# VectorE's work in an FFN chunk spread out and reordered, and the gate rows spread by two rounded products

**Profiler page.** One profiled execution on the slowest core, in us unless ns is written; L12 is line 12 of the kernel. 1 busy time (PEld: TensorE's weight loads), 2 busy tenths in 40 slices (PEclk: granted clock), 3 DMA queues, 4 the chain that ended last, 5 costly groups with the idle time before them and its releaser, 6 DMA issues.

```text
span 1052.8 us, 17121 instructions
## 1 busy us (share of the span) xinstructions
PE 1012.4 (96%) x6905; PEld 896.1 (85%) x6905; DVE 884.8 (84%) x1381; ACT 431.5 (41%) x601; POOL 126.5 (12%) x196
## 2 busy tenths in 40 slices
PE   3999999999999999999999999999999999999997
PEld 2899998987875799999999999999787559999995
DVE  6999999978988899999979998997897678766665
ACT  0556433322463444444344643342237244443342
POOL 1015504003000000000000390310300000000000
PEclk9899999989999999999989999999998999999999
DMA  9999999852363689998957995997235247654641
GB/s 344 356 332 346 322 320 333 279 152 80 120 220 121 240 290 329 319 347 315 320 205 251 324 339 178 337 331 217 80 87 174 81 141 267 234 197 166 237 161 40
DMA packets 183882, 250.85 MB, mean 238 GB/s; under 512 B 21676, under 2 KB 131568, under 8 KB 183804
## 3 DMA queue, kind: packets, MB, share of 16 engines
q1 hardware_dynamic: 183804, 249.77, 69.7%
HBM read 248.70 MB, written 1.05 MB: 237 GB/s over the span
## 4 chain that ended last, share of the span: by engine, by line
PE 77%; DVE 12%; DMA 6%; issue 2%; ACT 2%; SPq 1%; POOL 0%; POOLq 0%; DVEq 0%; ACTq 0%
PE PS L676 11%; PE PS L675 11%; PE PS L674 10%; PE PS L797 9%; PE PS L698 5%; PE PS L701 5%; PE PS L702 5%; DMA arena<-in_ada_w_dram 4%; PE PS L882 3%; PE PS L1023 3%; PE PS L804 2%; DVE acc L1132 2%; DVE w_in_lo L1203 2%; DMA xn<-in_ada_w_dram 1%; PE PS L585 1%
## 5 line engine op out<-in xcount | busy, mean ns | idle before, releaser
L674 PE MATMUL PS<-u_hi,w_in_hi 128*128 128x256 f32 x1280 | 352.1, 275 | 0.0
L675 PE MATMUL PS<-u_lo,w_in_hi 128*128 128x256 f32 x1280 | 352.0, 275 | 0.0
L676 PE MATMUL PS<-u_hi,w_in_lo 128*128 128x256 f32 x1280 | 352.0, 275 | 0.0
L674 PEld LDWEIGHTS PS<-u_hi,w_in_hi 128*128 128x128 f32 x1280 | 245.6, 192 | 1.2
L675 PEld LDWEIGHTS PS<-u_lo,w_in_hi 128*128 128x128 f32 x1280 | 245.6, 192 | 1.0
L676 PEld LDWEIGHTS PS<-u_hi,w_in_lo 128*128 128x128 f32 x1280 | 245.8, 192 | 0.0
L1203 DVE TENSOR_TENSOR w_in_lo<-w_in_ring,w_in_hi 128x2048 fp32r<-128x2048 f32 x88 | 201.3, 2294 | 21.8 <-ACT w_in_hi L1789 21.8
L1789 ACT ACTIVATE w_in_hi<-w_in_ring 128x2048 fp32r<-128x2048 f32 x88 | 167.5, 1907 | 6.5 <-DMA w_in_ring<-in_ffn_w_dram 6.4
L1782 ACT ACTIVATE arena<-PS 128x256 f32<-128x256 f32 x88 | 33.7, 384 | 245.1 <-PE PS L676 233.9
L698 PE MATMUL PS<-w_out_hi,h_parts 128*128 128x512 f32 x320 | 127.0, 397 | 3.8 <-DVE h_parts L1197 3.8
L1800 ACT ACTIVATE w_out_hi<-w_out_ring 128x1024 fp32r<-128x1024 f32 x80 | 80.3, 1050 | 118.5 <-PE PS L702 118.5
(11 more groups left out here) (343 smaller groups left out, 1368.4 us busy)
## 6 DMA issues: line engine op xcount, KB each, us to landing
w_in_ring<-in_ffn_w_dram SPq DMA_DIRECT2D x88, 1024.0 KB, 7.8
arena<-in_ada_w_dram SPq DMA_DIRECT2D x30, 2048.0 KB, 8.2
w_out_ring<-in_ffn_w_dram SPq DMA_DIRECT2D x44, 1024.0 KB, 7.0
w_in_ring<-in_w_in_dram SPq DMA_DIRECT2D x6, 1024.0 KB, 7.1
w_in_ring<-in_w_in_dram SPq DMA_DIRECT2D x10, 512.0 KB, 5.6
w_out_ring<-in_w_out_dram SPq DMA_DIRECT2D x4, 1024.0 KB, 6.5
w_in_ring<-in_w_in_dram SPq DMA_DIRECT2D x2, 2048.0 KB, 8.8
w_in_ring<-in_w_out_dram SPq DMA_DIRECT2D x4, 1024.0 KB, 6.8
```

Source lines behind the costliest of these rows:

```text
L674: pe.matmul(y, hi, u_moving(u_hi, kt), start=(i == 0), stop=False)
L675: pe.matmul(y, hi, u_moving(u_lo, kt), start=False, stop=False)
L676: mm = pe.matmul(y, lo[:, kt, half, :], u_moving(u_hi, kt), start=False, stop=(i == KT - 1))
```

**Starting point.**

| | before |
|---|---|
| time, median of 3 | 1049.12 us (1047.61 to 1053.38) |
| time of the profiled execution | 1054.62 us |
| its span | 1052.8 us |
| mean granted TensorE clock, share of full | 0.982 |
| PE busy | 1012.4 us (96%) |
| DVE busy | 884.8 us (84%) |
| ACT busy | 431.5 us (41%) |
| DMA | 250.85 MB, mean 238 GB/s |
| chain that ended last: PE, DVE, DMA | 77%, 12%, 6% |

**Computes.**

```python
cs = silu(c)
for l in range(2):
    mod = (cs @ ada_w[l] + ada_b[l]).reshape(1, 3, 3, 1024)      # shift, scale, gate of 3 parts
    shift, scale, gate = mod[:, :, 0, None], mod[:, :, 1, None], mod[:, :, 2, None]
    u = x * (1 + scale[:, 0]) + shift[:, 0]
    y = (silu(u @ w13a) * (u @ w13g)) @ w2                       # FFN
    x = layer_norm(ALPHA * x + 0.5 * gate[:, 0] * y)
    ...                                                          # mixer, then a second FFN
```

**Patch.**

1. `spread_gate`: ScalarE makes a rounded copy of `acc` (`gate_high`, into `acc_2`), VectorE makes what is left (`gate_low`, in place), and TensorE does two fp32r matmuls in place of one fp32 matmul. `gate_low` stands on VectorE between the product of tile 0 (`h`) and the low output weight of tile 1. `copy_gate` now reads PSUM in the paired order.
2. In chunks 1 to 9 of each FFN the high part of `h` is made by ScalarE (`h_high`) in place of VectorE.
3. In these chunks VectorE's order is: low output weight 0, `h` 0, (gate), low output weight 1, low `h` 0, half of low input weight 0, `h` 1, the other half, low `h` 1, the tables of the mixer, 3 steps of the `ada_w` block, low input weight 1, the other 5 steps. Before, it was both low output weights, then all of `h` 0, low input weight 0, all of `h` 1, low input weight 1, the 8 steps, the tables.
4. In the last chunk of the first FFN each low output weight stands right before its tile. The loads of the mixer's parameters go out at chunk 9 in place of 7. Waits count the steps anew.

```diff
+        gate_hi, gate_lo = over("gate_hi", "acc_2", [P, AW]), over("gate_lo", "acc", [P, AW])
...
+        def acc_steps(n):
+
+            return 8 * n + sum(gate_of(k) is not None for k in range(n))
+
+        def gate_hi_free(n):
+
+            return max([0] + [SUMMED[k] for k in range(n) if ACC_AT.get(k, 0) == 1])
...
             def spread_gate(n):
 
-                pe.wait_ge(sem("acc_step"), n * 8 + 8)
-                pe.wait_ge(sem("gate_ready"), gate_of(n))
+                pe.wait_ge(sem("acc_step"), acc_steps(n + 1))
+                pe.wait_ge(sem("gate_step"), 2 * gate_of(n) + 1)
                 if n:
                     pe.wait_ge(sem("prm_ready"), 1 if n < ADA[1, 0][0] else 2)
-                pe.matmul(PS[:, 7, :], ones[:, :], acc[:, :], start=True, stop=True).then_inc(sem("ada_summed"), 1)
+                pe.matmul(paired(PS[:, 7, :]), ones[:, :].bitcast(F32R), moving_pairs(gate_hi[:, :]), start=True, stop=False)
+                pe.matmul(paired(PS[:, 7, :]), ones[:, :].bitcast(F32R), moving_pairs(gate_lo[:, :]), start=False, stop=True
+                          ).then_inc(sem("ada_summed"), 1)
 
             def first_in(l, f):
 
...
+                if ACC_AT.get(n, 0) == 1 and ts[0] == 0:
+                    v.wait_ge(sem("ada_summed"), max(SUMMED[k] for k in range(n) if gate_of(k) is not None))
...
+            def gate_low(n):
+
+                v.wait_ge(sem("gate_step"), 2 * gate_of(n) + 1)
+                v.tensor_tensor(gate_lo[:, :], acc[:, :], gate_hi[:, :].bitcast(F32), ALU.subtract).then_inc(sem("acc_step"), 1)
...
                                 ).then_inc(sem("h_step"), 1)
+                if 2 <= tile % 22 < 20:
+                    return
                 v.wait_ge(sem("h_step"), tile * 2 + (2 * ft + 1))
                 v.tensor_copy(parts[:, 2 + ft, :], ring[:, ft, :]).then_inc(sem("h_step"), 1)
+                h_low(ft, tile, ring, parts)
+
+            def h_low(ft, tile, ring=h_ring, parts=h_parts):
+
                 v.wait_ge(sem("h_step"), tile * 2 + (2 * ft + 2))
                 v.tensor_tensor(parts[:, ft, :], ring[:, ft, :], parts[:, 2 + ft, :].bitcast(F32), ALU.subtract
                                 ).then_inc(sem("h_done"), 1)
+
+            def w_in_low_half(slot, ft, tile, half):
+
+                kts = slice(4 * half, 4 * half + 4)
+                v.wait_ge(sem("w_in_high"), tile + 1)
+                ins = v.tensor_tensor(w_in_tile(w_in_lo, slot, ft)[:, kts], w_in_tile(w_in_ring, slot, ft)[:, kts],
+                                      w_in_hi[ft][:, kts, :, :].bitcast(F32), ALU.subtract)
+                if half == 1:
+                    ins.then_inc(sem("w_in_split"), 1)
 
             def w_in_low(slot, ft, tile):
 
@@ -1208,25 +1241,41 @@
                 v.tensor_tensor(w_out_lo[slot][:, ft, :], w_out_ring[slot][:, ft, :], (w_out_hi_last if tile % 22 >= 20 else w_out_hi)[ft][:, :].bitcast(F32), ALU.subtract
                                 ).then_inc(sem("w_out_split"), 1)
 
-            def ffn_chunk(l, f, c):
+            def ffn_chunk(l, f, c, tables=None):
 
                 slot = ff_group(f, c) % 2
                 tile = ff_tile(l, f, c)
-                by_tile = c == 0
-                for ft in range(0 if by_tile else 2):
-                    w_out_low(slot, ft, tile + ft)
-                for ft in range(2):
-                    if by_tile:
+                n = ADA[l, f].get(c)
+                loaded = None if n is None else n + 1 if n < 10 else n - 1
+                if c in (0, CHUNKS - 1):
+                    for ft in range(2):
                         w_out_low(slot, ft, tile + ft)
-                    ffn_tile(ft, tile)
-                    if c != CHUNKS - 1 and not by_tile:
-                        w_in_low(1 - slot, ft, tile + (2 + ft))
-                if by_tile:
-                    for ft in range(2):
-                        w_in_low(1 - slot, ft, tile + (2 + ft))
-                if c in ADA[l, f]:
-                    n = ADA[l, f][c]
-                    ada_block(n, ada_w_sb, "ada_loaded", n + 1 if n < 10 else n - 1)
+                        ffn_tile(ft, tile)
+                    if c == 0:
+                        for ft in range(2):
+                            w_in_low(1 - slot, ft, tile + (2 + ft))
+                    if tables is not None:
+                        tables()
+                    if n is not None:
+                        ada_block(n, ada_w_sb, "ada_loaded", loaded)
+                    return
+                w_out_low(slot, 0, tile)
+                ffn_tile(0, tile)
+                if c - 1 in ADA[l, f] and gate_of(ADA[l, f][c - 1]) is not None:
+                    gate_low(ADA[l, f][c - 1])
+                w_out_low(slot, 1, tile + 1)
+                h_low(0, tile)
+                w_in_low_half(1 - slot, 0, tile + 2, 0)
+                ffn_tile(1, tile)
+                w_in_low_half(1 - slot, 0, tile + 2, 1)
+                h_low(1, tile)
+                if tables is not None:
+                    tables()
+                if n is not None:
+                    ada_block(n, ada_w_sb, "ada_loaded", loaded, range(3))
+                w_in_low(1 - slot, 1, tile + 3)
+                if n is not None:
+                    ada_block(n, ada_w_sb, "ada_loaded", loaded, range(3, 8))
...
                 for c in range(CHUNKS - 1):
-                    ffn_chunk(l, 0, c)
+                    def tables():
+                        for k, ops in TABLE_AT.get(c, ()):
+                            table_ops(k, ops)
+
+                    ffn_chunk(l, 0, c, tables)
                     if l and c in (5, 6):
                         for k in range(2):
                             residual(l - 1, 2, 2 * (c - 5) + k)
-                    for k, ops in TABLE_AT.get(c, ()):
-                        table_ops(k, ops)
                     if c == 5:
                         v.wait_ge(sem("s5_step"), (l + 1) * S5_STEPS)
                         v.reciprocal(S5["rden"], S5["den"]).then_inc(sem("b_blk_ready"), 1)
@@ -1397,7 +1448,6 @@
                 tile = ff_tile(l, 0, CHUNKS - 1)
                 for ft in range(2):
                     w_out_low(0, ft, tile + ft)
-                for ft in range(2):
                     ffn_tile(ft, tile)
...
-                a.activation(gate_bc[s % 2][:, hf * 512:(hf + 1) * 512], PS[:, 7, :], ACT.Copy, scale=1.0 if s % 3 == 1 else 0.5
-                             ).then_inc(sem("gate_ready"), 1)
+                a.activation(halves2(gate_bc[s % 2][:, hf * 512:(hf + 1) * 512]), in_order(PS[:, 7, :]), ACT.Copy, scale=1.0 if s % 3 == 1 else 0.5
+                             ).then_inc(sem("gate_step"), 1)
+
+            def gate_high(n):
+
+                a.wait_ge(sem("acc_step"), acc_steps(n) + 8)
+                if gate_hi_free(n):
+                    a.wait_ge(sem("ada_summed"), gate_hi_free(n))
+                a.activation(gate_hi[:, :], acc[:, :], ACT.Copy).then_inc(sem("gate_step"), 1)
 
...
+            def h_high(ft, tile):
+
+                a.wait_ge(sem("h_step"), tile * 2 + (2 * ft + 1))
+                a.activation(h_parts[:, 2 + ft, :], h_ring[:, ft, :], ACT.Copy).then_inc(sem("h_step"), 1)
...
+                    if ft == 0 and c - 1 in ADA[l, f] and gate_of(ADA[l, f][c - 1]) is not None:
+                        gate_high(ADA[l, f][c - 1])
                     if not last:
                         if ft == 0:
                             a.wait_ge(sem(f"w_in_loaded{1 - slot}"), in_loads(l, ff_group(f, c + 1)))
-                        w_in_high(1 - slot, ft, tile + (2 + ft))
+                            w_in_high(1 - slot, ft, tile + (2 + ft))
+                        if c:
+                            h_high(ft, tile)
+                        if ft == 1:
+                            w_in_high(1 - slot, ft, tile + (2 + ft))
                 if not last:
                     if c - 1 in ADA[l, f] and gate_of(ADA[l, f][c - 1]) is not None:
```

More of the change, by code:

```diff
@@ L343, in load_ada @@
                 if n:
-                    sp.wait_ge(sem("acc_step"), n * 8)
+                    sp.wait_ge(sem("acc_step"), acc_steps(n - 1) + 8)
                 l, block = ada_at(n)
@@ L355, in load_ada_pair @@
                 if k >= 2:
-                    sp.wait_ge(sem("acc_step"), 80 + 2 * (k - 1))
+                    sp.wait_ge(sem("acc_step"), acc_steps(10) + 2 * (k - 1))
                     waited(sp)
@@ L459, in _ @@
                         load_blocks(ch - 3)
-                    if ch == 7:
+                    if ch == 9:
                         load_mixer_params()
@@ L524, in _ @@
                         load_ada_pair(k)
-                    sp.wait_ge(sem("acc_step"), 96)
+                    sp.wait_ge(sem("acc_step"), acc_steps(12))
                     waited(sp)
@@ L581, in ada_sum @@
             def ada_sum(n, out, w=1):
-                pe.wait_ge(sem("acc_step"), n * 8 + 8)
+                pe.wait_ge(sem("acc_step"), acc_steps(n) + 8)
```

(19 more changed lines are left out.)

**After the run.** The edit cost 1.1% of the run time.

| | before | after |
|---|---|---|
| median | 1048.69 us (6 runs) | 1060.24 us (6 runs, 1056.50 to 1065.09) |
| ratio, 95% interval | | 1.0107 [1.0088, 1.0126] |
| profiled execution, span | 1054.62, 1052.8 | 1059.54, 1057.7 |
| its mean granted TensorE clock | 0.982 | 0.984 |
| DVE busy in the profile | 884.8 us | 866.3 us |

The kernel became 1.1% slower: 1060.24 us lies above the range of 1036 to 1053 us.

The account below looks back on a forecast made before the run. TensorE, busy 96% of the span, was taken to bound the FFN chunks. 1049.1 - 5.3 (gate) - 4 (low-h waits) + 3 (new waits) = 1042.8 us; predicted 1043 us, range 1036 to 1053 us.

Parts of the forecast that it names:

- strongest rival: FFN chunks: ada-buffer loop about 17 us against about 16 us chunks, time near 1060 us; slower by over 0.5%: 0.14.
- 3 us of new waits: Ada buffer in the FFN chunks: reloads go out later and VectorE can fall behind, adding 3 us.
- 4 us back from the waits for h: TensorE's output product: about half of 3.8 us and most of 3.1 us of low-h waits go, 4 us together.
- this risk: FFN chunks: the low h of tile 1 now stands behind half a low input weight, about 1.15 us.
- 5.3 us from the gate: TensorE's gate: two fp32r matmuls take 0.43 us instead of 0.87 us; twelve gates give back 5.3 us.

**Why the prediction was wrong.**

The forecast was 1043 us, faster; measured was 1060.24 us against 1048.69 us. Its strongest rival said that the ada load and the steps with the weight between them form a loop longer than a chunk, and that the time would be near 1060 us. It named the loop that did it, and its size came out too, but the size in part by luck: its path to it, a microsecond in some 20 chunks, is not what happened, and about 4 us of the loss go, by an estimate, with a lower granted clock that it did not contain. It was given too little weight.

**The main cause.** In chunks 1 to 9 the changed kernel puts VectorE's low input weight of tile 1 (2.28 us) between the third and the fourth of the 8 ada steps. All 8 read one buffer, which is loaded again only when the last is done. It is held for 8.3 us in place of 6.3 us, and the block is wanted earlier in the chunk. VectorE waited 25.9 us for these blocks, against 2.5 us before. With that weight moved ahead of the 8 steps and nothing else changed, the waits fell to 0.4 us, the 36 inner chunks of the FFNs from 586.6 to 580.5 us (580.3 us before), and the time to 1050.45 us, ratio 1.0017 [0.9995, 1.0039] against 1.0107 [1.0088, 1.0126]. That is 9.8 of the 11.6 us. The chunks show 6.1 us of it. The other 3.7 us are about what the slope of time against mean granted clock gives for 0.9892 against 0.9845 (0.93 us for each 0.001, an estimate), and no run shows that the waits lower the clock: with both faults of the order mended there was no wait for a block, and the clock was 0.9844 all the same.

**"3 us of new waits": the first step that failed.** The prediction worked out the loop, an ada load of 8.5 us plus 8.3 us of steps and weight, near 17 us against a chunk near 16 us, kept it for its rival ("if later loads aren't quicker"), and booked 3 us in its sum, for which it gave no working. The chunks paid 6.1 us, by the run with the weight moved. The loads of the changed kernel show the period. Timeline of the queue's issues, first FFN:

```profile
109.43 0.55 SPq L355 DMA_DIRECT2D arena<-in_ada_w_dram  x1
126.22 0.55 SPq L355 DMA_DIRECT2D arena<-in_ada_w_dram  x1
142.83 0.56 SPq L355 DMA_DIRECT2D arena<-in_ada_w_dram  x1
159.81 0.55 SPq L355 DMA_DIRECT2D arena<-in_ada_w_dram  x1
176.41 0.55 SPq L355 DMA_DIRECT2D arena<-in_ada_w_dram  x1
```

They are 16.6 to 17.0 us apart. With the weight ahead of the steps they are 16.2 us apart, from 93.38 to 174.11 us over five chunks, with no wait. Later loads were not quicker: the ada load's median to landing over the whole program is 8.2 us before and after.

**How a late VectorE reaches TensorE was not seen.** The rival had TensorE wait a microsecond in some 20 chunks. It does not: 16 of the 17 plain chunks took 16.04 us, late block or not, so that the lateness is made up within the chunk. It comes through in a few, where something waits for the end of a block. One is chunk 2 of the first FFN. ScalarE, in the changed kernel:

```profile
70.71 1.28 ACT L1921 ACT_TABLE_LOAD   x1
76.46 0.45 ACT L1921 ACTIVATE s5p<-log_dt 64x8 f32<-64x8 f32 x2 [4.46 <-DVE prm L1446]
76.92 1.28 ACT L1839 ACT_TABLE_LOAD   x1
78.22 0.38 ACT L1839 ACTIVATE arena<-PS 128x256 f32<-128x256 f32 x1
```

An exponential waits for a copy that VectorE makes behind the block, and the SiLU of the next tile stands behind it on ScalarE. This chunk took 19.11 us, against 16.84 us before and 17.73 us with the weight ahead of the steps. The same chunk of the second layer's first FFN took 18.44 us, against 16.53 and 17.49 us. The other places are the chunks after a gate's block, where ScalarE's rounding waits for the last step (13.7 us in ten waits; 7.4 us with the weight moved) and the high input weight and the high h queue behind it. The worst of these, chunks 2 and 8 of the second FFN, took 17.74 and 17.63 us against 16.76 us before; that they owe it to this queue is read from the order and was not tried alone.

**"4 us back from the waits for h": the second step that failed, with the wrong sign.** The prediction expected half of 3.8 us and most of 3.1 us of TensorE's waits for the low h back. These waits grew from 3.8 + 3.1 us to 8.2 + 3.6 us. Besides, 16 of the 17 plain chunks took 16.04 us instead of 15.90 us, and each chunk 9 took 14.74 us, where 14.18 to 14.44 us are reached with both faults mended: the low h of tile 1 stands behind 1.22 us of weight and is late by a hair, too short a gap to stand among the waits. With this h put ahead of the half weight the 17 plain chunks took 270.9 us in place of 272.9 us, the 36 chunks 583.4 us in place of 586.6 us, and the kernel 1056.40 us. With the other weight already moved the same edit shortened the chunks by 5.8 us. So where 4 us of gain were booked, 3 to 6 us of loss came: in the sum this is a larger miss than that of the ada loop. The prediction named this risk, and set it off inside a sum that came out as a gain.

**"5.3 us from the gate": the size was right for TensorE, not for the kernel.** The fp32 product of 512 columns took 0.87 us, each rounded one 0.22 us. The Trainium skill, "FP8 and Floating Point Precision", TensorE Precision Notes, says that true fp32 takes four passes through the array; if a rounded product is one pass, which that section does not say, the ratio is 4, and the trace agrees with 0.87 to 0.22. Where VectorE was in time the gain came whole: with both faults of the order mended, nine of the 12 chunks with a gate took 16.33 us, 0.43 us less than the 16.76 us that eight of them took before, and all 12 took 198.5 us against 203.1 us, 4.6 us. But in the kernel before, with the gate alone changed, the time fell only to 1046.36 us, ratio 0.9981 [0.9958, 1.0004], and the 36 chunks by 1.0 us: a subtraction of 0.68 us on VectorE stood ahead of h, and TensorE's waits for h grew by 1.3 us.

**What stays open.** With both faults mended the chunks are 5.6 us shorter than before and the median is 1048.37 us against 1048.71 us. The mean granted clock of those executions was 0.9844 against 0.9885, which accounts for about 3.8 us by the slope within the executions of the kernel before (an estimate). The changed kernel, too, ran at 0.984 both times it was timed, but with the weight ahead of the steps it ran at 0.989, so the clock follows neither the time nor the gate. What sets it was not tried. So of the 11.6 us, 6.3 us stand in the 36 chunks and about 4 us go with the clock (an estimate); the rest, about 1 us, lies outside the chunks and was not followed. Nor was the high h on ScalarE tried alone, or the later loads of the mixer's parameters. VectorE waited 6.7 us in 14 waits for that high h; both are also in the kernel with the two faults mended, whose chunks are shorter than before, so they do not make the loss in the chunks.

**What to carry to other kernels.**

When an engine's order is rearranged, compute for every single buffer the loop of load, wait and hold: if load plus hold exceeds the period of the work, expect the excess in each round, however much less the engine has to do (here 8.2 us to landing and 8.3 us of hold against chunks of 15.9 us: loads 16.6 to 17.0 us apart). Nothing that does not read the buffer belongs between its first and its last reader, but where it goes instead matters as much: with the weight ahead of the 8 steps the kernel took 1050.45 us, with it behind all 8 it took 1072.81 us, as TensorE then waited for the weight. Read the clock beside the time before a few us are put down to an edit.

Work taken off the busiest engine by giving a little to the second busiest is worth its price only where the second is in time; look at where it is late first.

**What was not expected of the hardware.**

- Mean granted TensorE clock and time go together among executions of one unchanged kernel: 25 executions of the kernel before lay between 1044.30 us (0.992) and 1055.36 us (0.982), 0.93 us for each 0.001. A difference of 4 us between two kernels can go with this alone, and a single profile can hide or double it: the two profiles here are 4.9 us apart and the medians 11.6 us.
- In the profiles of the kernel before and of the changed kernel all of the lower clock lay outside the 36 inner FFN chunks: 1.00 over 40 to 200 us and 360 to 520 us, 0.87 and 0.91 over 200 to 240 us. Times of such stretches compare two kernels without the clock, where the times of the whole program do not.
- A wait of 0.14 us in each chunk shows in none of the rows of waits shown here: the modelled ends of matmuls overlap the next starts. It is seen in the distance from chunk to chunk.
